# A routed mixture-of-experts layer on one core: weight loads held back behind the first gather of token rows

**Profiler page.** How to read it: one execution, slowest core, us unless ns; L and a number is a source line. 1 busy time by engine, 2 the same in 40 slices (tenths; PEclk the granted TensorE clock), 3 DMA queues, 4 the chain that set the end, 5 groups by cost and what they waited for, 6 DMA issues and landing times.

```text
span 761.5 us, 10492 instructions
## 1 busy us (share of the span) xinstructions
PE 738.6 (97%) x3447; PEld 606.9 (80%) x3447; DVE 584.9 (77%) x709; ACT 392.0 (51%) x360; POOL 149.2 (20%) x121
## 2 busy tenths in 40 slices
PE   7999999999999999999999899999999999999995
PEld 6888888776888888887789677888888888888884
DVE  5884326764675766748768889999999999999985
ACT  5536333424222141323435267777777777777744
POOL 1000004102000000000054272523322323222313
PEclk9999999999999999999999999999999999999999
DMA  8989414211375472927372728799999999999992
GB/s 304 337 290 372 141 56 145 75 57 57 110 248 169 161 250 88 337 72 275 139 246 113 282 73 308 287 398 410 358 358 395 366 375 386 378 396 390 343 182 110
DMA packets 108996, 187.30 MB, mean 246 GB/s; under 512 B 7367, under 2 KB 58631, under 8 KB 108972
## 3 DMA queue, kind: packets, MB, share of 16 engines
q1 hardware_dynamic: 101420, 173.63, 62.9%
q0 software_dynamic: 5936, 11.71, 5.5%
q10 hardware_dynamic: 1616, 1.65, 0.7%
HBM read 180.00 MB, written 15.79 MB: 257 GB/s over the span
## 4 chain that ended last, share of the span: by engine, by line
PE 82%; DVE 9%; DMA 4%; issue 2%; ACT 1%; SPq 1%; POOL 0%; DVEq 0%; POOLq 0%; ACTq 0%
PE ps L1581 25%; PE ps L1583 25%; PE ps L1582 24%; DVE wsplit L893 2%; PE ps L1839 2%; PE ps L1931 1%; PE ps L1711 1%; DMA raw<-in_w_ada 1%; DVE raw L982 1%; DMA raw<-in_w_in 1%; PE ps L1772 1%; DMA raw<-in_w_out 1%; DVE raw L936 1%; PE ps L1875 1%; DMA work<-hf_rows,tok_idx 1%
## 5 line engine op out<-in xcount | busy, mean ns | idle before, releaser
L893 DVE TENSOR_TENSOR wsplit<-raw,wsplit 128x2048 fp32r<-128x2048 f32 x128 | 291.0, 2287 | 67.7 <-ACT wsplit L615 34.6
L802 ACT ACTIVATE wsplit<-raw 128x2048 fp32r<-128x2048 f32 x96 | 183.6, 1919 | 62.4 <-PE ps L1583 62.4
L1581 PE MATMUL ps<-wsplit,hgT 128*128 128x512 f32 x264 | 104.4, 395 | 1.1 <-DVE hgT L1363 1.1
L1583 PE MATMUL ps<-wsplit,hgT 128*128 128x512 f32 x264 | 103.0, 390 | 0.0
L1582 PE MATMUL ps<-wsplit,hgT 128*128 128x512 f32 x264 | 102.8, 389 | 0.0
L1581 PE MATMUL ps<-hT,wsplit 128*128 128x512 f32 x256 | 101.1, 395 | 1.1 <-DVE mx L1078 1.0
L1582 PE MATMUL ps<-hT,wsplit 128*128 128x512 f32 x256 | 99.6, 389 | 0.0
L1583 PE MATMUL ps<-hT,wsplit 128*128 128x512 f32 x256 | 99.6, 389 | 0.0
L936 DVE SCALAR_TENSOR_TENSOR raw<-raw,c_silu 128x256 f32 (+1 forms) x128 | 62.0, 485 | 13.7 <-DMA raw<-in_w_ada 9.7
L1581 PEld LDWEIGHTS ps<-wsplit,hgT 128*128 128x128 f32 x264 | 49.6, 188 | 11.1 <-issue 1.3
L1583 PEld LDWEIGHTS ps<-wsplit,hgT 128*128 128x128 f32 x264 | 49.5, 188 | 10.7
(11 more groups left out here) (310 smaller groups left out, 1214.0 us busy)
## 6 DMA issues: line engine op xcount, KB each, us to landing
raw<-in_w_exp_gate SPq DMA_DIRECT2D x32, 1024.0 KB
raw<-in_w_exp_up SPq DMA_DIRECT2D x32, 1024.0 KB
raw<-in_w_exp_down SPq DMA_DIRECT2D x32, 1024.0 KB
raw<-in_w_in SPq DMA_DIRECT2D x20, 1024.0 KB
raw<-in_w_ada SPq DMA_DIRECT2D x16, 1024.0 KB
raw<-in_w_ada SPq DMA_DIRECT2D x16, 512.0 KB, 5.6
expert_rows<-tmp SPq DMA_DIRECT2D x4, 1024.0 KB, 9.7
raw<-in_w_branch_a SPq DMA_DIRECT2D x4, 1024.0 KB
```

What stands on the lines that cost most here:

```text
L802: A_(wsplit[:, c, 0, :], raw[:, c, :], ACT.Copy).then_inc(hi_ready, 1)
L893: V.tensor_tensor(wsplit[:, n, 1, :], raw[:, slot, :], wsplit[:, n, 0, :].bitcast(F32), ALU.subtract).then_inc(lo_ready, 1)
L1581: nc.tensor.matmul(out, w_hi, m_hi_, start=first, stop=False)
L1583: return nc.tensor.matmul(out, w_lo, m_hi_, start=False, stop=last)
```

**Old kernel.**

- median of 3 runs: 761.75 us (761.73 to 763.98)
- the profiled execution, own time / span: 763.88 us / 761.5 us
- mean granted TensorE clock: 0.995
- TensorE busy: 738.6 us (97%)
- VectorE / ScalarE / GpSimd busy: 584.9 / 392.0 / 149.2 us
- first gather: issue on GpSimd, transposes on TensorE: 428.62 us, 435.64 us
- second gather: the same: 440.46 us, 444.94 us

**Reference program.**

```python
logits = jnp.dot(t, router_w)
probs = jax.nn.softmax(logits, axis=-1)
sel = (probs + router_bias).reshape(-1, N_EXPERT_GROUPS, EXPERTS_PER_GROUP)
group_score = jnp.sum(lax.top_k(sel, TOP_K)[0], axis=-1)
g_idx = jnp.argmax(group_score, axis=-1)
...
e_idx = g_idx[:, None] * EXPERTS_PER_GROUP + loc          # two experts of each token
...
g = jnp.einsum('td,edf->tef', t, w_gate)                  # D 1024, F 512, 16 experts
u = jnp.einsum('td,edf->tef', t, w_up)
a = jax.nn.silu(g) * u * combine[:, :, None]
y = jnp.einsum('tef,efd->td', a, w_down)
```

**Patch.** On the DMA queue of the weights (SyncE), only the first down chunk goes out together with the gate chunk; the second down chunk waits for `gathered` to reach 16, which is the landing of the first gather, and the two up chunks of tile 1 stand behind it in program order. On VectorE the split of tile 0's last up chunk, with the two steps of the table that follow it, comes after the low parts of the first rows instead of before them. The low parts of tile 1's rows, `rows_lo(1)`, come before `select(2)` and the split of chunk 1 of tile 0 instead of behind that split. TensorE makes 7 fillers ahead of the first transposes instead of 16.

```diff
--- before.py
+++ after.py
@@ -423,8 +423,9 @@
 
             sp.wait_ge(hf_saved, 16 * NT)
             load(0, w_gate[1, :, 0:4, :], 4)
-            for c in range(2):
-                load(c + 4, w_down[0, :, 2 * c:2 * c + 2, :], 2)
+            load(4, w_down[0, :, 0:2, :], 2)
+            sp.wait_ge(gathered, 16)
+            load(5, w_down[0, :, 2:4, :], 2)
             for c in range(2):
                 sp.wait_ge(lo_ready, M0 + 3 + c)
                 load(c + 2, w_up[1, :, 4 * c:4 * c + 4, :], 4)
@@ -1403,19 +1404,18 @@
             done()
             V.tensor_copy(slot_of[:, :], r_slots).then_inc(slots_ready, 1)
             ie = [P, TILES_MAX, E]
-            lo_n(M0 + 3, 3)
-            step(V.tensor_tensor(r_le, iota1[:, 0:TILES_MAX].unsqueeze(2).broadcast_to(ie),
-                                 r_cum.unsqueeze(1).broadcast_to(ie), ALU.is_gt))
-            done()
-            step(V.tensor_reduce(r_n, r_le, AX_X, ALU.add))
-            done()
-
             indices(1)
             for half in range(2):
                 dve.wait_ge((first_hi_half, hg_hi)[half], 1)
                 h_half = first_hi[:, 4 * half:4 * half + 4, :].rearrange("p k m -> p (k m)").bitcast(F32)
                 V.tensor_tensor(first_lo[:, 4 * half:4 * half + 4, :].rearrange("p k m -> p (k m)"),
                                 ps[:, 2 + half, :], h_half, ALU.subtract).then_inc((first_lo_half, hg_lo)[half], 1)
+            lo_n(M0 + 3, 3)
+            step(V.tensor_tensor(r_le, iota1[:, 0:TILES_MAX].unsqueeze(2).broadcast_to(ie),
+                                 r_cum.unsqueeze(1).broadcast_to(ie), ALU.is_gt))
+            done()
+            step(V.tensor_reduce(r_n, r_le, AX_X, ALU.add))
+            done()
             step(V.tensor_tensor(r_le, r_le, r_cum.unsqueeze(1).broadcast_to(ie), ALU.mult))
             done()
             step(V.tensor_reduce(r_first, r_le, AX_X, ALU.max))
@@ -1443,6 +1443,7 @@
 
             dve.wait_ge(hi_ready, M0 + 5)
             lo(0, 0)
+            rows_lo(1)
             select(2, expert_ahead(0))
 
             def hidden(i, up_used):
@@ -1476,7 +1477,6 @@
                     lo_c(0)
                 lo_c(1)
                 if not prev:
-                    rows_lo(i + 1)
                     indices(i + 2)
                 lo_c(2)
                 hidden(i, up_used)
@@ -1880,7 +1880,7 @@
             index(0)
             unread_products(10)
             index(1)
-            unread_products(16)
+            unread_products(7)
             pe.wait_ge(gathered, 16)
             for k in range(ND):
                 mm = nc.tensor.transpose(ps[:, 2 + k // 4, (k % 4) * P:(k % 4 + 1) * P], hg[:, k * P:(k + 1) * P],
```

More of the change, by code:

```diff
@@ L1405, in _ @@
             ie = [P, TILES_MAX, E]
+            indices(1)
+            for half in range(2):
+                dve.wait_ge((first_hi_half, hg_hi)[half], 1)
+                h_half = first_hi[:, 4 * half:4 * half + 4, :].rearrange("p k m -> p (k m)").bitcast(F32)
+                V.tensor_tensor(first_lo[:, 4 * half:4 * half + 4, :].rearrange("p k m -> p (k m)"),
+                                ps[:, 2 + half, :], h_half, ALU.subtract).then_inc((first_lo_half, hg_lo)[half], 1)
             lo_n(M0 + 3, 3)
@@ L1411, in _ @@
             done()
[L1413 to L1418, removed]
             step(V.tensor_tensor(r_le, r_le, r_cum.unsqueeze(1).broadcast_to(ie), ALU.mult))
```

**Effect.** The edit cost 0.62% of the run time.

The changed kernel takes 766.77 us (median of 8 runs, 766.16 to 771.61) against 762.58 us for the kernel before on the same chips; the ratio is 1.0062, 95% interval 1.0045 to 1.0078. It is slower, by 4.2 us of medians, and lies outside the forecast range of 761.2 to 765.6. The profiled execution took 766.81 us and has a span of 764.6 us.

The account below looks back on a forecast made before the run. Between 424 and 475 us TensorE, at full clock, waits only about 5 us. Earlier first rows net nothing; VectorE's order adds +1.1 and about 1.8 us, overlapping to about +1.7: 763.4 us, range 761.2 to 765.6.

Parts of the forecast that it names:

- The first gather would come 2.6 us sooner: First token rows' transposes: with fewer weight chunks ahead and nine fillers gone, rows land near 433.0, 2.6 us earlier.
- The second gather gives this back: GpSimd issues it after four table scatters the change does not move; TensorE waits 4 us instead of 1.46, net nothing.
- The second rows would still arrive as before: Second gather: about 4.4 us from issue to use on a quiet queue, so rows still arrive near 444.9.
- A pause of 4 us costs its length and no more: TensorE, done with two gate chunks near 440.9, waits 4 us for the second rows; no clock term counted.
- VectorE's new order delays its chain by 1.8 us: Second rows' low parts before select(2): VectorE's chain runs about 1.8 us later, feeding low parts TensorE awaits near 471.
- The direct cost to TensorE that the forecast saw: Index products, behind the second rows' low parts and select(2), move from 448.62 to about 449.7: +1.1 us on TensorE.
- The delayed split only hits another scatter: GpSimd's scatters: one beside a 2.29 us split took 2.23 us instead of 1.00; moving the split gains nothing.
- Its favourable case: GpSimd's scatters clear the split, second gather lands 2 us or more earlier, carrying 2.6 us through: 759.3 us; faster 0.12.

**Why the prediction was wrong.**

The main cause of the outcome: the change brings the first rows forward, but TensorE can use that only until it needs the second rows, and these come later than before, 13.62 us after the cast that writes `slot_of` instead of 11.96. Their gather is issued at the same time, and then its transfer runs beside the loads that were held back for the first gather: 4.96 us from the end of its descriptors to the transposes instead of 3.44. TensorE pauses for 5.81 us instead of 1.46, its granted clock falls to 0.50, and VectorE, which was busy without a break from 460 to 475 us, starts its chain late and in an order that costs it 1.1 us more.

With the held-back loads alone put into the old kernel, it took 766.38 us against 762.49, nearly all of the changed kernel's loss, but by another route. There the last up chunk goes out earlier and the weights had drained by 441.5 us; the transfer took 3.27 us. It was the descriptors that took 2.97 us instead of 1.04, beside a split of VectorE that the earlier first rows had brought forward. Common to both is that the second rows come late (2.0 us there, 1.7 us here) and that TensorE's clock falls in the pause.

- **The first gather would come 2.6 us sooner.** This was right. Counted from the cast that writes `slot_of`, the first transposes start 2.66 us sooner (2.66 us after it before, at the same moment as it after).
- **The second gather gives this back, as it is issued behind four scatters that the change does not move.** This was right. Its descriptors start 7.62 us after that cast instead of 7.48, and TensorE waits for it. This step is why no gain was forecast.
- **The second rows would still arrive as before, because the gather runs on a quiet queue.** This is the step that failed. It took the 4.4 us of the old kernel, in which the weights had drained, over to a kernel in which three megabytes start only at the landing of the first gather. The last of the three was issued only at 437.24, as its slot comes free with a split of VectorE that the change itself had put later (434.93 to 437.22; before, the chunk was issued at 435.37). The weights kept the DMA engines busy until 444 us, and from the end of the gather's descriptors to the transposes it took 4.96 us instead of 3.44. With the last up chunk held until the second gather had landed, this was 3.41 us. The term is +1.5 us; the forecast had zero.
- **A pause of 4 us costs its length and no more.** This failed as well: the forecast reckoned with a long pause and put its effect on the clock at nothing, without a reason. At 1.2 GHz the transposes took 1.97 us instead of 1.09, and the first products 0.43 us from one to the next instead of 0.23. With products that nobody reads put into the pause the granted clock stayed at 1.00 and the kernel took 764.88 us. The term is about +0.9 us on the path. The Trainium skill, page "TensorE: Matmul & The Clock Gate", section "What's actually happening", says of this clock that "the default state is throttled, and activity releases the throttle". The trace agrees: the granted clock fell while nothing ran, to 0.50, and was back at 1.00 from 450 to 452 us, after work had resumed at 446.02.
- **VectorE's new order delays its chain by 1.8 us.** This was right in kind and too large: from the low parts of one tile's rows to the next it took 23.85 us instead of 22.73, +1.1 us, and 23.84 with the clock kept up. With the low parts in their old place it was 23.18; the 0.45 us that stayed is a longer wait of VectorE for the index products, 1.27 us instead of 0.81. The direct cost to TensorE that the forecast saw, a wait for the index products, did not show in the changed kernel, as TensorE was itself late by then; with the clock kept up it did, at 0.65 us.
- **The delayed split only hits another scatter.** This was right for this kernel, where the descriptors of the second gather took 1.04 us in both. But it hangs on a few tenths of a microsecond. With the held-back loads alone, the split began 0.24 us ahead of the second gather's descriptors, and these took 2.97 us; in the old kernel it began 0.18 us behind them. The Trainium skill, page "SBUF — State Buffer", section "Who interferes with whom", says that a VectorE instruction with two inputs in SBUF contends with a GpSimd instruction that reads SBUF, and that issue order, not the shape of the operation, decides who blocks. The traces agree for GpSimd's side: a scatter 0.12 us ahead of a split took 1.00 us, and in another kernel one 0.05 us behind it took 3.10. One scatter that began 0.04 us behind a split got through in 0.99 us, so the recorded starts do not settle the closest cases. The splits took 2.29 us whether a scatter had begun before them or not, so that VectorE is kept out in its turn is not seen. The same section reports a probe in which a two-input `tensor_tensor` did not stall DMAs issued from GpSimd; for these indirect ones the measurement says otherwise, and it decides.

The forecast had the side right and the size wrong: +1.7 us instead of +4.2. Between the two traces the path grew by 0.1 us up to the gather's descriptors, 1.5 in its transfer, 0.9 by the clock and 1.1 on VectorE, 3.65 us in all; the forecast had only the last of the four, at 1.8, which it took for 1.7 in all. Its favourable case, 2.6 us less than the kernel before, comes to 759.15 us and not to the 759.3 that it gave. The half microsecond between 3.65 and the 4.2 of the medians is within the spread of the runs. What stays open is why a run of the kernel with the last up chunk held until the second gather has landed falls into one or the other of two groups 4 us apart. The start order of scatter and split may be the cause, but only the upper group was seen in a trace. For the same reason no run shows what the sharing of the DMA engines alone costs in time: its 1.5 us are read from the traces.

**What to carry to other kernels.**

A transfer that is held back to clear the way for one gather must be followed to where it goes: here it landed on the next gather, which the path needed more. Before an early arrival is counted as a gain, look for the next thing the engine waits for and ask what sets it. A long wait also needs a term for the clock that it may cost. And when indirect DMAs are issued by GpSimd beside long two-input operations of VectorE, compare their start times in the trace: who starts first by a tenth of a microsecond can decide over two.

**What the runs showed of the hardware.**

- Descriptors of an indirect DMA on GpSimd took 1.0 us alone, and up to 1.34 us beside short VectorE operations. Begun 0.05 us or more behind the start of a split of VectorE (2.28 us, both inputs in SBUF), they ended 0.8 to 1.0 us after the split; one that began 0.04 us behind took 0.99 us. Two scatters begun within the first of three splits in a row took 6.71 and 6.90 us, until after the third; a gather begun there took 2.84 us, until after the first. Beside the low parts of the first rows, which have one input in PSUM, a scatter took 0.99 us.
- From the end of its descriptors to the use of its rows a gather of 128 rows of 4 KB took 3.3 to 3.4 us in the five kernels where the DMA engines were quiet, and 5.0 and 5.4 us in two where weights moved beside it (at most 4.5 us in a third).
- TensorE's pauses of 1.46, 2.37 and 3.45 us left the granted clock at 1.00; in those of 3.96, 5.81, 6.29 and 7.47 us it fell to 0.50, and each was followed by transposes that took 1.97 us instead of 1.09.
